# Moving two weight copies to the end of their own slot, and their requests between those of the next place, in the expert stage of an eight-core decoder block

### What is the reference?

```python
def expert_block(args):
    xblk, e = args
    gu = xblk @ w_gate_up[e]          # 2048 x 1024, float32 in memory
    g, u = jnp.split(gu, 2, axis=-1)
    return (jax.nn.silu(g) * u) @ w_down[e]   # 512 x 2048
```

### What was edited?

- VectorE: the copies of pieces 4 and 5 of place r go from slot r+1 (behind the copies of pieces 2, 3 of r+1) to the end of slot r (behind the last result of r-1), and so ahead of the copies of pieces 2, 3 of r+1.
- Pool, slot r: the order is now pieces 0, 1 of r+1; results of r-2; token table; tokens of r+5; pieces 4, 5 of r; pieces 2, 3 of r+1.
- The down buffers of place u change with the parity of u as the gate buffers do, and `ring_free` waits for down of place u-2 without the lower bound.

```diff
--- before.py
+++ after.py
@@ -1057,7 +1057,7 @@
 
                 if u < NSU:
                     return kept[u // 2][i]
-                return kept[1 + (u % 2 if i < 4 else (u + 1) % 2)][i]
+                return kept[1 + u % 2][i]
 
             def pool_table(u):
                 pool.indirect_dma_start(out=tk[:, u, :], out_offset=None, in_=list_d,
@@ -1108,18 +1108,21 @@
                 for i in (4, 5):
                     pool_kept(2, i)
                 for r in range(NU):
+                    if NSU <= r + 1 < NU:
+                        for i in (0, 1):
+                            pool_weights(r + 1, i)
+                    if r >= 2:
+                        pool_out(r - 2)
                     if NSU <= r + 9 < NU:
                         pool_table(r + 9)
                     if r + NHG < NU:
                         pool_tokens(r + NHG)
-                    if NSU <= r + 1 < NU:
-                        for i in range(4):
-                            pool_weights(r + 1, i)
                     if r >= NSU:
                         for i in (4, 5):
                             pool_weights(r, i)
-                    if r >= 2:
-                        pool_out(r - 2)
+                    if NSU <= r + 1 < NU:
+                        for i in (2, 3):
+                            pool_weights(r + 1, i)
                 for u in (NU - 2, NU - 1):
                     pool_out(u)
                 for j in range(NY):
@@ -1136,7 +1139,7 @@
                 if i < 4:
                     eng.wait_ge(gu_done, u - 1)
                 else:
-                    eng.wait_ge(dn_done, 4 * max(u - 1, NSU))
+                    eng.wait_ge(dn_done, 4 * (u - 1))
 
             def act_hgT(u):
                 if u >= 2:
@@ -1190,9 +1193,6 @@
                     if NSU <= r < NU:
                         for i in (2, 3):
                             dve_copy(r, i)
-                    if NSU <= r - 1:
-                        dve_copy(r - 1, 4)
-                        dve_copy(r - 1, 5)
                     if r < NU:
                         dve.wait_ge(silu_done, r + 1)
                         if r >= 1:
@@ -1206,6 +1206,9 @@
                     if r >= 1:
                         for og in (1, 2, 3):
                             dve_result(r - 1, og)
+                    if NSU <= r < NU:
+                        for i in (4, 5):
+                            dve_copy(r, i)
 
             def pe_weights_in(u, i):
                 if u >= NSU:
```

### Where does the old version spend its time?

How to read it: one execution, slowest core, us unless ns; L and a number is a source line. 1 busy time by engine, 2 the same in 40 slices (tenths; PEclk the granted TensorE clock), 3 DMA queues, 4 the chain that set the end, 5 groups by cost and what they waited for, 6 DMA issues and landing times.

```text
span 2880.0 us, 27887 instructions; the slowest of 8 cores (2837.1 to 2880.0 us)
## 1 busy us (share of the span) xinstructions
PE 1931.2 (67%) x9672; PEld 847.9 (29%) x9672; DVE 1294.8 (45%) x1742; ACT 438.7 (15%) x568; POOL 732.7 (25%) x705
## 2 busy tenths in 40 slices
PE   0248999999999880866765666665766666665321
PEld 0023444444444440332322322232322222222000
DVE  0135544333358776144543434444444534444455
ACT  1123111000012221211110111110111111111111
POOL 0000000000000112344642435343534443332000
PEclk9668999999999995888886778787878888888555
DMA  9894766867767875998799887888889897882664
GB/s 183 181 222 104 127 130 118 157 127 141 131 184 204 176 161 103 185 170 154 144 163 184 154 151 129 161 147 153 148 150 164 149 167 143 162 144 66 253 253 168
DMA packets 117190, 454.39 MB, mean 158 GB/s; under 512 B 51880, under 2 KB 54312, under 8 KB 70336
## 3 DMA queue, kind: packets, MB, share of 16 engines
q0 software_dynamic: 92560, 348.67, 67.2%
q1 hardware_dynamic: 24496, 103.94, 10.9%
HBM read 1098.49 MB, written 77.71 MB: 408 GB/s over the span
## 4 chain that ended last, share of the span: by engine, by line
DMA 41%; PE 32%; DVE 13%; issue 5%; POOL 2%; another core or an unknown queue 2%; SPq 2%; ACT 1%; POOLq 1%; DVEq 0%; ACTq 0%
PE ps L921 23%; DMA w<-w_gate_up,widx 22%; DMA w<-w_down,widx 9%; DVE w L1168 5%; PE ps L1238 4%; DMA wa<-w_ada 3%; PE ps L1260 3%; DMA out<-ft 2%; DMA x_scr<-xb 2%; DMA xb<-x 1%; DVE ysb L1185 1%; DVE ft L1345 1%; POOL w L1086 1%; DVE ft L1347 1%
## 5 line engine op out<-in xcount | busy, mean ns | idle before, releaser
L1238 PE MATMUL ps<-w,hgT 128*128 128x512 bf16 x2112 | 633.4, 463 | 329.9 <-DVE w L1168 326.6
L1168 DVE COPY w<-w 128x4096 bf16<-128x4096 bf16 x360 | 430.5, 1228 | 570.8 <-DMA w<-w_gate_up,widx 439.0
L1086 POOL DMA_INDIRECT w<-w_gate_up,widx x240 | 291.2, 1213 | 617.6 <-DVE w L1168 562.1
L1238 PEld LDWEIGHTS ps<-w,hgT 128*128 128x128 bf16 x2112 | 225.5, 112 | 705.1 <-issue 561.7
L1260 PE MATMUL ps<-w,aT 128*128 128x512 bf16 x1056 | 280.3, 421 | 152.1 <-DVE w L1168 90.4
L921 PE MATMUL ps<-h,wc 128*128 128x512 bf16 x1536 | 336.5, 379 | 0.0
L1185 DVE SCALAR_TENSOR_TENSOR ysb<-ps,tk,gate 128x512 bf16<-128x512 f32 x264 | 187.1, 744 | 141.6 <-PE ps L1260 77.1
L921 PE MATMUL ps<-wo,yT 128*128 128x512 bf16 x1024 | 230.9, 385 | 1.2 <-DVE yT L678 1.2
L921 PEld LDWEIGHTS ps<-h,wc 128*128 128x128 bf16 x1536 | 147.9, 98 | 186.3 <-issue 11.9
L1260 PEld LDWEIGHTS ps<-w,aT 128*128 128x128 bf16 x1056 | 106.3, 106 | 296.4 <-issue 213.1
L403 POOL DMA_DIRECT2D wa<-w_ada x64 | 35.5, 556 | 568.0 <-PE ps L881 568.0
(11 more groups left out here) (174 smaller groups left out, 1561.6 us busy)
## 6 DMA issues: line engine op xcount, KB each, us to landing
wa<-w_ada POOLq DMA_DIRECT2D x64, 1024.0 KB, 10.0
xb<-x SPq DMA_DIRECT2D x16, 1024.0 KB, 11.4
x_scr<-xb SPq DMA_DIRECT2D x16, 1024.0 KB, 9.5
yy<-y_scr SPq DMA_DIRECT2D x16, 1024.0 KB, 7.6
x1t<-x_scr SPq DMA_DIRECT2D x16, 1024.0 KB, 5.6
out<-ft POOLq DMA_DIRECT2D x16, 1024.0 KB, 4.4
wc<-w_c POOLq DMA_DIRECT2D x8, 1536.0 KB, 12.6
w<-w_gate_up POOLq DMA_DIRECT2D x12, 1024.0 KB, 25.7
```

The source lines that it names most:

```text
L1086: pool.indirect_dma_start(out=kept[0][i][:, :], out_offset=None, in_=rows, in_offset=bass.IndirectOffsetOnAxis(ap=widx[:, u - NSU, i:i + 1 ...
L1168: dve.tensor_copy(out=home_of(u, i)[:], in_=kept[0][i][:]).then_inc(copied[i], 1)
L1238: m = pe.matmul(ps[half][:], lhsT=hgT[u % 2][:, 4 * i + k, :], rhs=w[:, k, half * DE:(half + 1) * DE], start=(i == 0 and k == 0), stop=(i ...
```

### How fast was the old version?

| | |
|---|---|
| median of 3 runs | 2865.26 us (2864.76 to 2877.34) |
| profiled execution | 2881.91 us |
| its span, core 1, the slowest | 2880.0 us |
| the other cores' spans | 2837.1 to 2868.9 us |
| TensorE busy in the span | 1931.2 us (67%) |
| VectorE busy | 1294.8 us (45%) |
| Pool busy | 732.7 us (25%) |
| mean granted TensorE clock, core 1 | 0.832 |

### What was expected?

Memory was taken to set the pace, with 190 us of idle DMA in the loading part; 134 us come back, less 17 left open, saving 117: 2865.3 - 117 = 2748 us, range 2675 to 2830.

### What happened to the run time?

The edit saved 3.7% of the run time.

The changed kernel takes 2761.98 us (median of 4 runs, 2760.08 to 2764.8) against 2867.45 (4 runs, 2864.76 to 2877.34): ratio 0.9629, 95% interval 0.9613 to 0.9645. The forecast was 2748, from 2675 to 2830.

The account below looks back on a forecast made before the run.

Parts of the forecast that it names:

- The hole and the request: Loading part: DMA idle 6.5 us per expert before the down pieces, 190 us; their request would go out 9.3 us earlier.
- The neighbour's slowing: Loading part: two cores sharing memory move 172 GB/s together, so of the 190 us idle only 134 come back.
- Rival A: Loading part: the idle hole closes and memory speed does not fall with it; all 190 us return, 2675 us; chance 6%.
- 165 us of saving: Loading part: estimated saving by the skill page's memory share, 14.7 MB a period in 41 us, instead of 134.
- The 17 us left open: Loading part: idle time remaining between requests, 0.6 us in each of 29 periods, taken off the 134 us.
- One core for all: Whole chip: all cores have the same stage, so core 1's 117 us saving was taken off the median, 2865.3.
- They need no landing, as N-1 is a repeat: VectorE's moved copies 4, 5 of a place whose requests move nothing: no waiting for landing, done by t = 5.6 us.
- The new wait before pieces 2, 3 of N+1: Copies 2, 3 of the repeat place queue behind down 5's landing; TensorE lacks them some 8 us, hidden if it catches up.
- rival B: TensorE becomes the bound at its lower clock: period 45 us, saving 49 us, 2816 us; chance 10%.
- rival D: Slower: down 5 lands together with the next loaded expert's pieces 0, 1; hole 5.6 us, period 48.0, 2903 us; chance 9%.
- Rival C: No change: the hole moves from before the down pieces to before gate pieces 2, 3; 2855 to 2875 us; chance 6%.
- The end: Last four or five slots, loading nothing: copies 2, 3 come 2.4 us later, 10 us at most, offset by a down copy.

Follow-up runs that it names:

- odd cores silent: Kernel before and changed kernel, expert-stage weight requests of cores 1, 3, 5, 7 moving nothing; even cores span 2701.3 to 2725.6 us before, 2577.0 to 2636.3 changed.
- the variant: Changed kernel, but in the last four places copies 4, 5 come in the old order, behind copies 2, 3 of the next place; ratio 0.9629.

### Why was the prediction right, and where it was not?

**The hole and the request, right.** Laid out: down 4 asked for at t = 7.1 after piece 1's landing. Measured 8.8 (1885.99 to a request at 1894.82): the request for piece 1 of N+1 started 2.6 us after the copy instead of 2.0, and two of the requests between took 1.4 and 1.7 us instead of 1.0. Down 5 landed 14.5 us behind piece 3, laid out 15.5. The share rose to 0.97, as forecast.

**The neighbour's slowing, 56 us, much too large.** The sum took it that of the 190 us of hole 134 come back, because both cores at work would move 172 GB/s. That rate came from four short stretches. But the whole part of the kernel before already said 155 GB/s at a share of 0.86, which is 180 GB/s while the engines are busy, and after the change it is 173 at 0.97, 178: a fall of 1%. Added up over stretches of 1 us from 1150 us to the last landing, the DMA share gives these busy times:

| core | last landing, before and after | busy, before and after |
|---|---|---|
| 0 | 2584, 2423 | 1256, 1265 |
| 1 | 2594, 2441 | 1246, 1260 |
| 5 | 2585, 2467 | 1250, 1261 |
| 0, odd cores silent | 2427, 2299 | 1090, 1096 |

What the other cores' loads cost is real: 1256 busy us on core 0, against 1090 with the odd cores silent. But most of it was there before the change. Closing the holes added 9 to 14 us, and not 56. Rival A said that the speed does not fall at all; its time, 2675, is refuted, but in this step it was nearer than my forecast.

The Trainium skill's rule (HBM Reference, Specifications), that a core alone gets about 425 GB/s and about 358 when both stream, agrees with the pieces at 4.9 and 6.25 us. Its 165 us of saving, an estimate, stand nearer to the 153 of core 1 than my 134.

**The 17 us left open, too small, and in the wrong place.** I put 0.6 us into every period. In the steady stretch of core 1 hardly anything is left (share 0.99), and asking still earlier gave nothing (ratio 0.9686 against 0.9649). Yet over core 1 as a whole some 31 us stay idle (1291 less 1260), most of them in two pauses:

```profile
1340.00:1360.00 20.00, 16.30 (x87) 7.69 (x86) 13.56 (x16) 3.62 (x5) 12.32 (x11) 0.91 0.31 56
1400.00:1420.00 20.00, 14.94 (x74) 6.80 (x73) 11.37 (x14) 3.62 (x5) 11.94 (x10) 0.83 0.33 75
```

On core 5 it is 56 us (1317 less 1261). My layout of one period could not show them, as it had no expert with three places.

**How the number came out.** For core 1, idle time fell from 198 to 31 us and busy time rose by 14: 153 us, where I had 117. For core 5 it fell from 185 to 56 and rose by 11: 118 us to the last landing, 106 in the span. My 117 is close to that by luck: the slowing was priced at 56 and cost 11, what stays open at 17 and cost 56, and the core was another.

**One core for all, wrong.** I took core 1's saving for the chip's. The metric follows the slowest core, and there the saving was 106. Core 5 from 1150 us to its last landing before, the same after, and two stretches of it after:

```profile
1150.00:2585.00 1435.00, 955.07 (x4332) 413.01 (x4332) 621.71 (x659) 198.07 (x258) 661.49 (x546) 0.78 0.87 157
```

```profile
1150.00:2467.00 1317.00, 886.44 (x4277) 400.35 (x4278) 610.27 (x649) 197.13 (x254) 641.61 (x541) 0.82 0.96 171
1516.00:1535.00 19.00, 14.31 (x71) 6.42 (x69) 10.73 (x12) 3.03 (x4) 11.45 (x10) 0.82 0.20 39
1678.00:1697.00 19.00, 13.32 (x68) 6.17 (x68) 11.18 (x12) 3.03 (x4) 11.53 (x10) 0.91 0.24 47
```

I read them as experts with three places: two slots without a landing follow each other there, as in the two pauses of core 1. How many such experts a core has, and so which core is the slowest, would then hang on the routing. Until the third place's copies are made, the staging buffers still hold its expert, nothing can be asked for, and the share is 0.20 and 0.24: holes that this change doesn't close. Later the core catches up with slots that each load an expert; three of them take 118 us, against 109 before, while the share of its neighbour, core 4, is 1.01 where it was 0.83. That this is the reason wasn't tried apart.

**"They need no landing, as N-1 is a repeat", wrong as a rule, harmless here.** I read a request that moves nothing as one that is done at once. In these runs it was reported done behind what was asked for ahead of it. In the changed kernel Pool asks for 4, 5 of N-1 ahead of 2, 3 of N, and the copies at 1890.01 wait 0.81 us; in the old order VectorE's part alone is 3.6% slower. The layout came out right by luck, because Pool's order happens to match VectorE's; I had priced Pool's swap only by how early it asks.

**The new wait before pieces 2, 3 of N+1, right.** 3.8 to 5.8 us instead of the 7 laid out, and hidden: interleaving the copies changed nothing. With it fall rival B (the mean granted clock is 0.81, as before, and the DMA engines stay at 0.97) and rival D (down 5 didn't share its landing with the gate pieces of the next expert). Rival C, no change, is refuted by the ratio.

**The end, half right.** The slots that load nothing are longer, 14.0 us where the variant has 11.8: 2.3, laid out 2.4. There are some four of them, and the down copy that I set against it doesn't make up for them: core 1 spans 7 us less in the variant.

### What carries over to other kernels?

When transfers set the pace, look for the stretch in which nothing is asked for, and find whose queue the next request stands in; two queues that free and ask for the same buffers must be moved together. Count a request that moves nothing as a place in line. To price what the neighbour takes away when a core's idle time is closed, divide the mean rate of the whole part by its share (155 by 0.86 here), and not only the rates of short stretches. Look for the periods that differ from the one laid out, and make the sum for each core, as the slowest one afterwards may be another.

### What did the runs show of the hardware?

- An indirect request whose indices are all out of bounds was reported done 18 us after it was made, when the two 2 MB pieces ahead of it had landed (1850.07 to 1868.17, VectorE's part alone); in Pool's part alone it was 14 us.
- A 2 MB piece lands every 4.9 us with the odd cores silent and every 5.2 to 6.8 us with all at work (cores 1 and 5 of the changed kernel). The changed kernel moves 197 GB/s on core 0, counted as written on the core, in the first case, 177 in the second.
- A core's first bytes after an idle stretch come 1.8 to 2.8 us after the request starts (2.4 at 1829.61 in the kernel before, 1.8 at 1872.19 in Pool's part alone, 2.8 at 1875.20 in VectorE's part alone).
